# Products without a reader in TensorE's waits at seventeen stage borders

## What was changed

A helper `keep_warm(bank, n)` multiplies the identity with itself n times in fp32 into a bank of PSUM that nobody reads before it is written again. Calls of it stand ahead of waits of TensorE at stage borders; at four of the places a further wait is put ahead of the call (the end of the gated-linear, mixture and block-attention stages, and the border before the product with `w_o`).

```diff
+    def keep_warm(self, bank, n):
+
+        for _ in range(n):
+            self.nc.tensor.matmul(self.ps[:, bank, 0:P], self.ident[:], self.ident[:], start=True, stop=True)
...
                 for i, (r, t, c0) in enumerate(TILES1):
+                    self.keep_warm(7, (28, 0, 10, 4, 4)[i])
                     pe.wait_ge(normed, i + 1)
...
+                        if u == N - 1:
+                            self.keep_warm(0, 10)
                         yield
...
+                self.keep_warm(7, 14)
                 for it in range(turns):
...
+                self.keep_warm(7, 14)
                 pe.wait_ge(loaded, 16 * len(loads))
...
+                        if i == 0:
+                            self.keep_warm(2 * (c % 4), 10)
                         pe.wait_ge(ys_lo, 4)
...
+                pe.wait_ge(dve_out, KD + 5)
+                self.keep_warm(2 * (at["a", 4] % 4), 14)
                 pe.wait_ge(mx_lo, KD)
...
+                self.keep_warm(4, 10)
                 for i in range(ND - 2):
...
+                self.keep_warm(7, 10)
                 self.fm_product3(S.both(pe, 0, slab_view(KD, 16)), 0, x, ps[0:16, 0, :], low_done, m=16)
...
+                pe.wait_ge(centred, 1)
+                self.keep_warm(ybank[0], 14)
...
+                        self.keep_warm(5, (5, 0, 0, 5)[t])
                         pe.wait_ge(normed, t + 1)
...
+                self.keep_warm(5, 8)
                 pe.wait_ge(g_done, 1)
...
+                self.keep_warm(4, 9)
                 pe.wait_ge(rh_done, TT)
...
+                pe.wait_ge(centred, 1)
+                self.keep_warm(0, 14)
...
+                self.keep_warm(0, 4)
                 turn_tile(0)
+                self.keep_warm(0, 6)
                 turn_tile(1)
...
+                self.keep_warm(7, 10)
                 hidden(0, 0)
...
+                self.keep_warm(7, 8)
                 for it in range(N + 5):
...
                 self.tm_product3(pe, S, 0, 4, (oh, ol), w_read, y_done, banks_free(pe))
+                pe.wait_ge(centred, 1)
+                self.keep_warm(0, 14)
```

## The program it belongs to

```python
def reference(x, ...):
    x = first_block(x, meta_tokens, norm1_g, w_in, ...)   # s5_mixer + diff_attention, conv_glu_ffn
    return second_block(x, gla_w_in, ..., ln_g, ln_b)

def second_block(x, ...):
    for i in range(DEPTH_2):
        j = i // 2
        if i % 2 == 0:
            h = gla_mixer(x, ...)
        else:
            h = nsa_mixer(x, ...)
        x = layer_norm(DN_ALPHA * x + h, ln_g[i, 0], ln_b[i, 0])
        f = moe_ffn(x, w_router, b_router, w_gate, w_up, w_down)
        x = layer_norm(DN_ALPHA * x + f, ln_g[i, 1], ln_b[i, 1])
    return x
```

## Baseline

| | before |
|---|---|
| time, median of 3 (range) | 2103.13 us (2100.41 to 2103.22) |
| the profiled execution's own time (its span) | 2106.5 us |
| TensorE busy (weight loads apart) | 1968.3 us, 93% |
| VectorE / ScalarE / GpSimd busy | 62% / 47% / 8% |
| mean granted clock of TensorE | 0.962 |
| HBM read, written | 299.41 MB, 17.89 MB |

### Its profile

The page is one execution under the profiler, slowest core; times in us unless marked ns, Lnnn a source line. Parts: engine busy times, 40 slices in busy tenths (PEclk is TensorE's granted clock), DMA queues, the critical chain, the costliest instruction groups (busy, mean ns, idle before and its releaser), DMA issues. The chain is left out here.

```text
span 2106.5 us, 29678 instructions
## 1 busy us (share of the span) xinstructions
PE 1968.3 (93%) x11912; PEld 1641.4 (78%) x11912; DVE 1306.7 (62%) x1835; ACT 988.4 (47%) x1432; POOL 167.2 (8%) x214
## 2 busy tenths in 40 slices
PE   5998998999999999999997999989998999799996
PEld 5988887989899878687676888868776667688885
DVE  7884543734444433542446899985537873799997
ACT  4442433623222222333345777753115883677774
POOL 3433000100000000000011100020000000200002
PEclk9999998999999999899998999999998999899998
DMA  7433211522232232122142999972630001299994
GB/s 222 99 86 101 65 56 41 133 81 81 81 101 97 83 100 82 60 87 80 41 150 68 373 395 392 383 276 72 180 114 16 21 22 61 96 382 399 388 387 172
DMA packets 165256, 322.39 MB, mean 153 GB/s; under 512 B 35664, under 2 KB 101904, under 8 KB 165120
## 3 DMA queue, kind: packets, MB, share of 16 engines
q1 hardware_dynamic: 148464, 282.92, 38.7%
q0 software_dynamic: 11888, 31.85, 5.0%
q10 hardware_dynamic: 4768, 5.72, 0.8%
HBM read 299.41 MB, written 17.89 MB: 151 GB/s over the span
## 5 line engine op out<-in xcount | busy, mean ns | idle before, releaser
L2346 PE MATMUL ps<-m_ws,m_xbT 128*128 128x512 f32 x1344 | 314.5, 390 | 0.0
L2346 PEld LDWEIGHTS ps<-m_ws,m_xbT 128*128 128x128 f32 x1344 | 251.9, 188 | 52.1
L2564 DVE TENSOR_TENSOR m_ws<-ring,m_ws 128x2048 fp32r<-128x2048 f32 x112 | 255.9, 2287 | 14.7 <-ACT m_ws L2406 13.4
L2406 ACT CAST m_ws<-ring 128x2048 fp32r<-128x2048 f32 x112 | 213.0, 1907 | 41.6 <-PE ps L2315 24.2
L214 DVE TENSOR_TENSOR mx_ws<-ring,mx_ws 128x2048 fp32r<-128x2048 f32 x44 | 101.9, 2316 | 175.1 <-ACT mx_ws L210 175.0
L2315 PE MATMUL ps<-m_ws,m_hT 128*128 128x512 f32 x672 | 167.1, 398 | 0.2
L1454 PE MATMUL ps<-xT_hi,mx_ws 128*128 128x258 f32 (+2 forms) x736 | 164.6, 316 | 0.0
L2315 PEld LDWEIGHTS ps<-m_ws,m_hT 128*128 128x128 f32 x672 | 122.2, 188 | 24.4 <-issue 1.0
L2561 DVE TENSOR_TENSOR m_ws<-ring,m_ws 128x2048 fp32r<-128x2048 f32 x56 | 128.1, 2287 | 16.0 <-ACT m_ws L2404 15.7
L1454 PEld LDWEIGHTS ps<-xT_hi,mx_ws 128*128 128x128 f32 x736 | 121.4, 188 | 9.9
L2404 ACT CAST m_ws<-ring 128x2048 fp32r<-128x2048 f32 x56 | 107.0, 1911 | 41.4 <-PE ps L2346 29.1
(11 more groups left out here) (592 smaller groups left out, 4283.5 us busy)
## 6 DMA issues: line engine op xcount, KB each, us to landing
ring<-in_moe_w_gate SPq DMA_DIRECT2D x112, 512.0 KB, 5.7
ring<-in_moe_w_up SPq DMA_DIRECT2D x112, 512.0 KB, 7.9
ring<-in_moe_w_down SPq DMA_DIRECT2D x56, 1024.0 KB, 8.2
ring<-in_w_up SPq DMA_DIRECT2D x22, 1024.0 KB, 5.1
ring<-in_w_in SPq DMA_DIRECT2D x16, 1024.0 KB, 7.2
ring<-in_gla_w_in SPq DMA_DIRECT2D x12, 1024.0 KB, 5.3
ring<-in_w_down SPq DMA_DIRECT2D x11, 1024.0 KB, 4.9
ring<-in_nsa_w_in SPq DMA_DIRECT2D x10, 1024.0 KB, 9.7
```

What stands on the lines that cost most here:

```text
L2346: ins = nc.tensor.matmul(ps[:, it % 2, :], xbT[:, blk % 2, a, 4 * half + k, :].bitcast(F32R), v[b][:, k, :], start=(half == 0 and k == 0 a ...
L2406: nc.scalar.copy(part(q, 0).rearrange("p (k j w) -> p j k w", k=4, j=2), x.rearrange("p (j k w) -> p j k w", k=4, j=2)).then_inc(hi_done, 1)
L2564: ins = V.tensor_tensor(o, x.rearrange("p (j k w) -> p j k w", k=4, j=2), x0, ALU.subtract)
```

## Forecast, written ahead of the run

TensorE, 93% busy, was taken to set the pace inside each stage. Some 34 us saved at borders, less 8 us given back and 2 us for outlasting products, left 24 us: 2103 - 24 = 2079 us, 8 in 10 between 2064 and 2095 us.

## Measured

The edit hardly moved the run time (+0.25%).

| | before | after |
|---|---|---|
| median of 20 runs | 2103.6 us | 2109.72 us |
| range | 2100.41 to 2109.86 us | 2104.82 to 2114.65 us |
| ratio (95% interval) | | 1.0025 (1.0018 to 1.0032) |
| span of the profiled execution | 2106.5 us | 2103.4 us |
| mean granted clock of TensorE, profiled execution | 0.962 | 0.980 |

The kernel became 0.25% slower, at a higher clock. The two profiled executions lie at opposite ends of their ranges, so here the traces tell where time went, and the medians tell how much. The clock records of all seven traces hold two values, 1.00 and 0.50; a stretch that holds both reads between them.

A forecast was written before the change was run, and what follows sets the result against it.

The forecast's parts named there:

- The mechanism: At stage borders TensorE waits, then runs at half speed; one border costs about 3.3 us beyond the wait.
- too short for the clock to fall: In border waits, the added products leave only idle stretches too short to lower TensorE's clock; no length given.
- the missing half of the clock: Over the whole run, 0.038 x 2106.5 = 80 us, part of it idle or in stretches VectorE sets.
- they mostly fit: Ten products (2.3 us) and fourteen (3.2 us warm) mostly fit border waits of 3.6, 4.2 and 9.5 us.
- took off 2 us: Deduction of 2 us from the gain for added products that outlast their wait.
- the waits that carried the estimate: TensorE's waits of 3.6, 4.2 and (two together) 9.5 us, where the added products come.
- The estimate for a product at the fast clock: One added fp32 product is two records, about 0.23 us warm and 0.46 us cold.
- about a dozen paying borders: Borders each with 4 to 6.6 us of slow running after them save 2 to 3.3 us, together some 34 us.
- taken off 8 us: Mixture and block-attention borders give back 8 us: TensorE chains with ScalarE and VectorE, weight transfers at full share behind.
- The strongest objection: Products start late or cold after block changes, outlast waits by 1 us at seventeen places: about 2118 us; slower: 0.08.

The follow-up runs named there:

- the first experiment: Changed kernel without the 66 added products of the six places, all others kept: 2095.77 us against 2105.22 us for the kernel before, ratio 0.9952.

## Review

### Why the prediction was wrong

The prediction was 24 us faster, 2079 us; measured was 6 us slower, 2109.7 against 2103.6 us. The main cause: at six of the places the added products stand behind the wait that they were meant to fill, and delay the real work by 20.5 us in the trace. The six are the starts of the attention, mixing, gated linear attention, compression and block attention stages, and a wait for a PSUM bank in the mixing stage. With these 66 products alone the kernel became 10.4 us slower, and with all the others but these 0.5% faster.

**The mechanism was right.** The prediction held that TensorE falls to half its clock in a wait at a border, so that the work behind runs slowly for a while, some 3.3 us lost in all, and that products in the wait prevent it. Before the down product it did so: after a wait of 3.60 us a pair of 128x512 products took 1.05 us at a granted clock of 0.50 (743.30 to 744.20 us), and 0.62 us at 1.00 (747.95 to 748.40 us). With ten products in that wait the pair takes 0.62 us from the start, and TensorE is 2.9 us further ahead behind this border, close to the 3.3 us forecast. Not every wait of this length did it: before the change the products behind the 3.16 us for the bank in the mixing stage took 0.39 and 0.28 us at once, at 1.00. Which idle stretch is too short for the clock to fall, as the prediction has it, is not shown: it was 1.00 behind 1.36 us here, and behind 1.64 us in the attention stage 0.60 in one kernel and 1.00 in another.

**The clock rose about as much as forecast.** The prediction put the missing half of the clock at 0.038 x 2106.5 = 80 us and counted on 34 us of it; 0.038 is what 0.962 lacks of 1.00, the higher of the two values in the clock records. In the two profiled executions it fell to 0.020 x 2103.4 = 42 us, by 38 us; by medians the clock was 0.963 in the eleven executions of the kernel before that stand beside the first experiment, and 0.977 in the twenty of the changed kernel, which is about 29 us. But the mean is taken over the waits and the added products too (from 737.80 to 741.30 us, with TensorE idle, the kernel before reads 0.90), and the time did not follow.

**The step that failed: "they mostly fit".** The prediction compared the products' time with the length of the waits, and took off 2 us for all that outlast them. It did not ask where in TensorE's program the wait stands. At five places the products are the first instructions behind a block's barrier. At the start of attention in the kernel before, the drains of VectorE, SyncE and GpSimd ahead of the barrier ended at 186.5, 187.0 and 187.1 us, and the barrier's records stand at 187.2 to 187.3 us on all five engines. TensorE had idled 5.45 us when its first product followed, while VectorE split the weights; the split was done 0.8 us ahead of the barrier's end, so nothing was left to wait for. Real work began 0.11 us behind the barrier before the change and 5.05 us behind it after. At the sixth place the wait for the bank stood ahead of the products, and the operands were ready when it ended. One of the waits that carried the estimate, 4.2 us for the mixing stage's first operands, lies to 0.5 us ahead of its barrier: 3.66 us were left behind it, and fourteen products and the step to the real product took 5.23 us.

The six delays add up to 20.5 us. Some 10 us are left of them further into the stages, since the real work behind five of the places ran at a granted clock of 0.50 before (its first 1.9 to 5.9 us) and at four of them runs at 1.00 now, at compression at 0.74 over the first 3.1 us: 9.4 us against the trace of the kernel before, 10.8 us against that of the kernel without these 66 products. Most of it comes from the starts of attention and compression and from the bank wait (3.4, 2.1 and 3.8 us against the kernel before). At the start of mixing, where most of the wait lies behind the barrier, the products came out about 1 us ahead, no more than that place differs by without any product.

**The cost of a product there.** The estimate for a product at the fast clock was 0.23 us, from products of 16 and of 4 columns. Issued straight behind work, at the end of attention, twenty records (ten products of 128 columns) took 2.40 us, 0.24 us a product, at a granted clock of 1.00. Behind the idle barrier at the start of attention twenty-eight took 5.18 us, 0.37 us a product, since they start at 0.50 (184.54 to 187.20 us): where twice as many stood there, the first fourteen records took 3.33 us and the other forty-two 5.57 us. So the products themselves ran in the slow stretch, where they should have prevented it.

**Shown by taking the six apart.** Without the 66 products of the six places, all others kept, the kernel took 2095.77 us against 2105.22 us before: 0.48% faster by the ratio. With these 66 alone it took 2115.65 us, 0.59% slower, and with twice as many 2135.0 us, 0.29 us for each further product. That the products are free and the clock's gain is lost elsewhere is thereby refuted for these six.

**The size of the gain was overrated as well.** The forecast counted about a dozen paying borders of 2 to 3.3 us, 34 us in all. With products at five borders only (program start, end of attention, the product with `w_o`, the down product, the entry to the projection of block attention) the kernel was 0.29% faster (2098.06 against 2102.65 us by the medians). The products in and ahead of the two mixture stages, alone, gave a ratio of 1.0 (0.999 to 1.0011). For them the prediction had taken off 8 us together with block attention; the whole of their share should have gone. There TensorE runs faster at the border, but the router's products behind it then wait longer for ScalarE (7.8 us, in place of 5.7 to 7.1 us in the kernels without the added products), and its last group starts 14.0 to 14.2 us behind the barrier with the added products and 14.0 to 14.5 us without. A lead of up to 2 us that some traces have at the first expert product no longer shows at the stage's end.

**The other side had been named.** The strongest objection in the prediction was that the products start late or cold behind the block change, with 1 us at each of seventeen places and the clock still falling. (Its 2118 us should read 2103 + 17 = 2120 us.) It was this mechanism, at six places, with 1.6 to 4.9 us each, and the clock did rise.

**What stays open.** The effect of the 66 products alone (1.0059) and of all the others (0.9952) multiply to 1.0011, and the whole change measured 1.0025 (1.0018 to 1.0032). The intervals of the two are wide enough for the difference of some 3 us; no run looked for a further cause. Nor did a run put the products of the five places ahead of their barriers. What takes the lead inside the mixture stages, behind the router, is not shown.

### To carry to other kernels

Before work is put into a wait, ask which instruction holds the engine there. In these runs, what came ahead of that instruction in TensorE's own program filled the wait (3.60 us idle before the down product became 1.36 us), and what came behind a barrier or a bank's semaphore delayed the real work by 1.57 to 4.94 us, as far as it outlasted what was left to wait for. The name beside a wait in the profile doesn't always tell. Of the five barriers, three were laid to TensorE's own sequencer in the kernel before (`PEq`: 5.4, 3.0 and 2.6 us); the other two were laid to VectorE, whose data came later still (4.2 and 3.9 us), though only 3.66 and 0.91 us of them lay behind the barrier. So the time of the barrier itself has to be read.

A higher mean clock is no gain by itself: the changed kernel had 0.975 to 0.983 in its executions, the kernel before 0.962 to 0.966, and the changed one was slower. Without the 66 products the clock was the same, 0.977 to 0.981, and the time some 14 us shorter.

### What the runs showed of the hardware

The clock also fell in places without any change, and not in the same ones in each trace. In the attention stage the kernel before and the kernel with the mixture products alone run the same program, and behind the same idle time of 1.64 us the same eight records took 2.03 us in the first and 1.32 us in the second; from 303.31 to 305.30 us the granted clock was 0.60 in the first and 1.00 in the second:

```profile
303.31 2.03 PE L1198 MATMUL ps<-da_wT,h 16*128 16x128 f32 x8 [1.64 <-DVE h L1265]
```

```profile
303.14 1.32 PE L1203 MATMUL ps<-da_wT,h 16*128 16x128 f32 x8 [1.64 <-DVE h L1270]
```

The stage took 161.4 us between its barriers in the one and 159.5 us in the other. With the products of the five borders alone it took 157.4 us; of these 4 us, then, only about 2 can be laid to the products at its end. So one pair of profiles can put a 0.25% change on the wrong side: here the two profiled spans differ by 3.1 us the other way than the medians of 20 runs.
